# Two output tiles of a dense projection advanced together, their products alternating between two PSUM banks

### What is the reference?

```python
def squared_relu_mlp(h, w1, w2):
    return jnp.square(jax.nn.relu(h @ w1)) @ w2

def short_conv_mixer(h, w_in, conv_w, w_out):
    b_gate, c_gate, u = jnp.split(h @ w_in, 3, axis=-1)
    v = c_gate * u
    ...
    return (b_gate * conv) @ w_out
```

### What was edited?

`project` takes the tiles in pairs. For each chunk it issues the high-by-high matmul for both tiles, then high by low for both, then low by high for both, so successive matmuls write two banks by turns and each tile of a pair ends one matmul apart. Both banks of a pair are waited for ahead of the pair's first matmul, and hooks run after the six matmuls of a chunk. The numbers of matmuls and weight loads and their shapes are the same. `quad` and `by_token` are not touched.

```diff
-                    for t in range(nt):
-                        if j == 0 and b.t + t >= 4:
-                            pe.wait_ge(*m["tile_free"].upto(t - 3))
+                    for pair in range(0, nt, 2):
                         for k in range(nk):
                             c = j * nk + k
-                            if t == 0 and x_sem is not None:
+                            if pair == 0 and x_sem is not None:
                                 pe.wait_ge(*x_sem.upto(c + 1))
-                            w = slice(k * nt * P + t * P, k * nt * P + (t + 1) * P)
-                            last = three(ps[:, (b.t + t) % 4, 0:n], WH[:, s, w], WL[:, s, w], cols(xh, c), cols(xl, c),
-                                         c == 0, c == nu * nk - 1)
-                            count += 1
-                            if count in hooks and count % nk:
-                                hooks[count]()
-                        if t == nt - 1:
-                            last.then_inc(*m["used"].tick())
-                        elif j == nu - 1:
-                            last.then_inc(*m["tile_done"].tick())
-                        if count in hooks and count % nk == 0:
-                            hooks[count]()
+                            if c == 0:
+                                for t in (pair, pair + 1):
+                                    if b.t + t >= 4:
+                                        pe.wait_ge(*m["tile_free"].upto(t - 3))
+                            for i, (w_, x_) in enumerate(((WH, xh), (WH, xl), (WL, xh))):
+                                for t in (pair, pair + 1):
+                                    w = slice(k * nt * P + t * P, k * nt * P + (t + 1) * P)
+                                    last = nc.tensor.matmul(ps[:, (b.t + t) % 4, 0:n], w_[:, s, w], cols(x_, c),
+                                                            start=(c, i) == (0, 0), stop=(c, i) == (nu * nk - 1, 2))
+                                    if k == nk - 1 and i == 2:
+                                        if t == nt - 1:
+                                            last.then_inc(*m["used"].tick())
+                                        elif j == nu - 1:
+                                            last.then_inc(*m["tile_done"].tick())
+                            for _ in range(2):
+                                count += 1
+                                if count in hooks:
+                                    hooks[count]()
```

### What did one profiled run look like?

One profiled execution on the slowest core, in us unless ns is written; L12 is line 12 of the kernel. 1 busy time (PEld: TensorE's weight loads), 2 busy tenths in 40 slices (PEclk: granted clock), 3 DMA queues, 4 the chain that ended last, 5 costly groups with the idle time before them and its releaser, 6 DMA issues.

```text
span 1938.0 us, 25422 instructions
## 1 busy us (share of the span) xinstructions
PE 1898.1 (98%) x9430; PEld 1553.8 (80%) x9430; DVE 973.7 (50%) x1633; ACT 761.4 (39%) x1306; POOL 765.4 (39%) x325
## 2 busy tenths in 40 slices
PE   7999999999999999999999999999999999999998
PEld 6887688888888788888888888898866688888886
DVE  6655367643354544235444333743688444344444
ACT  6776544322323351233222222423599642222221
POOL 4422043543444234454545444355300135445452
PEclk9999999999999899999999999999999999999999
DMA  5212032332323223973333332234112023323321
GB/s 190 66 44 66 12 108 70 115 104 87 106 87 100 64 83 109 161 193 103 98 98 96 105 102 97 78 100 138 36 34 66 16 83 119 98 87 97 98 90 62
DMA packets 52238, 177.55 MB, mean 92 GB/s; under 512 B 5527, under 2 KB 5911, under 8 KB 52152
## 3 DMA queue, kind: packets, MB, share of 16 engines
q1 hardware_dynamic: 47952, 166.22, 27.0%
q10 hardware_dynamic: 4200, 10.15, 3.5%
HBM read 166.88 MB, written 9.47 MB: 91 GB/s over the span
## 4 chain that ended last, share of the span: by engine, by line
PE 92%; DVE 5%; ACT 2%; issue 1%; POOL 0%; DMA 0%; DVEq 0%; ACTq 0%
PE ps L422 27%; PE ps L424 27%; PE ps L423 27%; PE ps L909 1%; PE ps L895 1%; DVE arena L2237 1%; PE ps L540 1%; DVE arena L2214 1%; PE ps L932 1%; ACT arena L1117 1%; PE ps L605 1%; DVE arena L1635 0%; PE ps L826 0%; PE ps L510 0%; ACT arena L1168 0%
## 5 line engine op out<-in xcount | busy, mean ns | idle before, releaser
L383 POOL TENSOR_TENSOR WL<-raw,WH 128x1024 fp32r<-128x1024 f32 x295 | 735.8, 2509 | 1115.6 <-ACT WH L996 1115.6
L422 PE MATMUL ps<-XH,WH 128*128 128x512 f32 (+1 forms) x1280 | 497.7, 389 | 12.2 <-DVE XL L1586 11.0
L996 ACT ACTIVATE WH<-raw 128x1024 fp32r<-128x1024 f32 x295 | 304.5, 1053 | 509.3 <-PE ps L424 463.4
L423 PE MATMUL ps<-XL,WH 128*128 128x512 f32 (+1 forms) x1280 | 495.8, 387 | 0.0
L424 PE MATMUL ps<-XH,WL 128*128 128x512 f32 (+1 forms) x1280 | 495.6, 387 | 0.0
L422 PE MATMUL ps<-HH,WH 128*128 128x512 f32 x1080 | 424.7, 393 | 0.8 <-DVE HL L1948 0.8
L423 PE MATMUL ps<-HL,WH 128*128 128x512 f32 x1080 | 421.8, 391 | 0.0
L424 PE MATMUL ps<-HH,WL 128*128 128x512 f32 x1080 | 421.7, 390 | 0.0
L422 PEld LDWEIGHTS ps<-XH,WH 128*128 128x128 f32 x1280 | 243.0, 190 | 62.3 <-issue 12.9
L424 PEld LDWEIGHTS ps<-XH,WL 128*128 128x128 f32 x1280 | 242.7, 190 | 48.0
L423 PEld LDWEIGHTS ps<-XL,WH 128*128 128x128 f32 x1280 | 243.0, 190 | 47.5
(11 more groups left out here) (253 smaller groups left out, 1718.3 us busy)
## 6 DMA issues: line engine op xcount, KB each, us to landing
raw<-in_weights SPq DMA_DIRECT2D x301, 512.0 KB, 3.5
tab<-arena ACTq DMA_DIRECT2D x1, 5120.0 KB, 77.3
arena<-tab SPq DMA_DIRECT2D x16, 256.0 KB, 2.9
ftab<-arena ACTq DMA_DIRECT2D x1, 2080.0 KB, 23.5
h<-in_xT SPq DMA_DIRECT2D x8, 256.0 KB, 8.7
out_T<-h SPq DMA_DIRECT2D x8, 256.0 KB, 2.1
arena<-ftab ACTq DMA_DIRECT2D x4, 256.0 KB
arena<-in_pT ACTq DMA_DIRECT2D x1, 512.0 KB, 3.5
```

Source lines behind the costliest of these rows:

```text
L383: nc.gpsimd.tensor_tensor(WL[:, s, :], raw[:, s, :], WH[:, s, :].bitcast(f32), SUB)\
L422: nc.tensor.matmul(out, wh, xh, start=start, stop=False)
L423: nc.tensor.matmul(out, wh, xl, start=False, stop=False)
L996: nc.scalar.activation(WH[:, s, :], raw[:, s, :], ACT.Copy).then_inc(*m["whi"].tick())
```

### How long did it take before?

| | before |
|---|---|
| median of 3 runs | 1942.34 us (1936.31 to 1946.03) |
| the profiled execution, its own time | 1939.8 us |
| its span in the profile | 1938.0 us |
| TensorE matmul, busy | 1898.1 us (98%) |
| TensorE weight load, busy | 1553.8 us (80%) |
| VectorE, busy | 973.7 us (50%) |
| ScalarE, busy | 761.4 us (39%) |
| GpSimd, busy | 765.4 us (39%) |
| TensorE's longest wait for another engine | 11.0 us, once, in a call of `quad` |
| all its waits of L422 for the HL tiles | 0.8 us |
| mean granted TensorE clock, share of full | 0.987 |

### Did it help?

Slower: a run takes 0.71% more time than it did.

The change makes the kernel slower: 1952.38 us, median of 6 runs (1949.24 to 1957.34), against 1939.53 us for 6 runs of before. The ratio is 1.0071, with a 95% interval of 1.0054 to 1.0089. The profiled execution took 1951.01 us, its span is 1949.2 us, 11.2 us longer than before.

The account below looks back on a forecast made before the run. The prediction took TensorE's stream of matmuls, 92% of the chain that ended last, to bound the kernel. With the rate unchanged it added 1.4 us at the end to 1942.3, say 1944 us, range 1932 to 1955.

Parts of the forecast that it names:

- slower by over 0.5%: Whole kernel: the outcome of a time more than 0.5% above before, given a chance of 0.15.
- the sum: Whole kernel: 1942.3 us before plus 1.4 us at the end, say 1944 us.
- The rate stays: Dense projections: a matmul still starts about every 0.227 us, since a change of bank saves nothing visible.
- The rival in which alternating matmuls run closer: Dense matmuls: alternating banks saves 0.013 us on each of 6,600, giving about 1856 us; faster by over 0.5% had chance 0.11.
- Landing together costs at the end: Last projection: about 0.7 us for the queued eviction and as much again for an addition of squares, 1.4 us.
- Elsewhere TensorE hardly waits: Ahead of the end: no loss; longest activation wait 11.0 us in unchanged `quad`, L422's waits for HL tiles 0.8 us.

### Why was the prediction right about the rate and wrong about the price?

The forecast was 1944 us, 1.4 us more than before, and most likely no change beyond 0.5%. The kernel took 1952.38 us against 1939.53, about 13 us or 0.71% more. The time lies inside the range, 1932 to 1955, but that is the width of the range and not the account: the case that came, slower by over 0.5%, had a chance of 0.15, and the sum held a ninth of the loss.

**The rate stays: right.** It was read from single bank changes in the kernel before, where the distance was the same 0.23 us as inside a tile. With a change at nearly every step it is still 443 matmuls in 100 us, before and after. With the old order put back in 456 of the 6,864 matmuls that `project` issues, so that the rest still alternated, the kernel took 1941.8 us, ratio 0.9998 (0.9984 to 1.0012). Alternating neither pays nor costs anything that these runs can see. The rival in which alternating matmuls run closer, worth some 86 us, did not appear.

**Landing together costs at the end: right in kind, half in size.** Forecast 1.4 us, measured 3.0 (from the last dense matmul to the first output step 7.3 us against 4.3). The queued VectorE work, an eviction and an addition of squares, gave an idle time of TensorE of 1.16 us, close to the forecast. The term missed is what comes behind: 16 small matmuls took 3.06 us instead of 1.93, at a granted clock of 0.59 where it had been 1.00. Four transposes took 1.11 us instead of 0.65, at 0.50 instead of 0.98, but they did so too in two kernels that had no such idle time, so that their 0.5 us is not shown to come from the change.

**"Elsewhere TensorE hardly waits": the step that failed.** The prediction put everything ahead of the end at nothing, because TensorE's waits for activations had been short. That took short waits for room to spare, and it looked at activations, where the new waits are for banks that VectorE has to empty. The absence of such waits before said only that banks came in time, not by how much. At each of the two products with 256 columns that follow a projection of two tiles, the second bank was free 0.7 us before it was wanted; VectorE lost a start of 2.5 us and the stream lost 1.8 us in that wait, 1.9 in all, twice. In the output projection of the first block the second bank came free just before it was wanted; a pair wants both banks 1.4 us sooner, and TensorE lost that. With the small projections behind it, these places outside the tail hold 6.2 us.

**The main cause** of the 0.71% is therefore the pair as the unit of landing and of waiting at a few exposed places, where VectorE's work on a tile is not hidden behind matmuls. With the new order in those 456 matmuls, which stand at these places, and nowhere else, the kernel took 1951.57 us, ratio 1.0055 (1.003 to 1.0079); with the old order in them and the new one everywhere else no loss was left (0.9998, as above). Two ways lead to it. Landing together is the one at the 256-column product and at the end: with three products in a row per bank, the first tile lands 0.45 us sooner and the loss at each 256-column product fell from 1.9 to 1.5 us (whole kernel 1.0039, 1.0021 to 1.0058). Waiting for both banks is the one at the output projection: with the tiles landing apart again, its wait of 1.22 us stayed. That kernel, new order in all units but the last, took 1945.4 us, ratio 1.0025 (1.0008 to 1.0041); its trace shows 1.4 us of an excess of 4.8, and the remainder is not settled.

The Trainium skill, Perfetto Trace Analysis, section Optimizing Tensor Performance, says that independent matmul groups should rotate through PSUM banks so that the emptying of one overlaps the matmuls of the next. This trace agrees: before, the first of the two banks was emptied behind the second tile's matmuls; a pair that fills both at once takes that away, and at the 256-column product it was 2.5 us of overlap.

### What carries over to other kernels?

A change that leaves an engine's work alone but lets two results land together moves the first result later by nearly a whole tile (here 2.5 us, where a tile had been 2.72 us ahead of the next). Look for the places where a consumer's work on it is followed by someone who needs the buffer or the value, and read the slack there (when the buffer came free, when it was wanted), since a wait of zero can mean ample room or, as at the 256-column product, 0.7 us. Where interleaving is wanted for another reason, keep the old order at those few edges; here no loss was left with it (0.9998, 0.9984 to 1.0012).

### What did the runs show of the hardware that was not expected?

Idle time just ahead of small matmuls can cost twice. Here are the stretches of the 16 small matmuls and of the four transposes at the end, first before, then after (the stretch, its length, busy time and count of matmuls, weight loads, VectorE, ScalarE and GpSimd, the granted clock, the DMA share and GB/s):

```profile
1926.75:1928.68 1.93, 1.92 (x18) 1.84 (x17) 0.08 (x1) 0.63 (x1) 0.00 (x0) 1.00 0.00 0
1929.31:1929.96 0.65, 0.65 (x4) 0.41 (x4) 0.00 (x0) 0.00 (x0) 0.00 (x0) 0.98 0.00 0
```

```profile
1936.37:1939.43 3.06, 3.06 (x18) 2.97 (x17) 0.00 (x0) 0.29 (x1) 0.00 (x0) 0.59 0.00 0
1940.07:1941.18 1.11, 1.11 (x4) 0.71 (x4) 0.00 (x0) 0.00 (x0) 0.00 (x0) 0.50 0.00 0
```

The granted clock was 1.00 and 0.98 in them before, and 0.59 and 0.50 after: the lower of its two levels (1.2 GHz) for most of the 16 matmuls and for all of the transposes. It fell early in the 16, behind an idle time of 1.16 us and eight other small matmuls: the starts of the first five are 0.11 us apart and the later ones 0.21. The kernel with the new order at the exposed places alone has the same idle time and takes 2.96 us for the 16. Where the first tile of the pair lands 0.45 us sooner, the idle time was 0.70 us and the clock held through the 16 matmuls (1.93 us, at 0.98), but not through the transposes (1.12 us, at 0.50). The transposes stand behind another 0.64 us of idle time in every one of these kernels. They were slow in all but the kernel before, also in the two kernels where TensorE went straight from the last dense matmul to the column sums.

The clock also falls at places that a change doesn't touch. In the kernel with the old order at the exposed places, the stretch from 171 to 189 us, ahead of all those places, had a mean granted clock of 0.79, and the trace fell some 6.5 us behind the kernel before around it. The kernel with the new order everywhere, which runs the same matmuls in the same order up to there, had 1.00, as the kernel before had (first the kernel with the old order at the exposed places, then the kernel before):

```profile
171.00:189.00 18.00, 16.80 (x101) 12.25 (x99) 9.62 (x26) 15.26 (x30) 4.71 (x2) 0.79 0.17 59
```

```profile
171.00:189.00 18.00, 17.17 (x126) 12.24 (x124) 12.74 (x42) 16.59 (x37) 4.72 (x2) 1.00 0.20 59
```

So a single execution of this kernel is known to a few microseconds at best; the kernel before ranged from 1933.91 to 1946.23 us in 27 runs. Differences of 2 us had to be read from the place in the trace, not from the total.
